# A two-layer hybrid decoder with a routed mixture of experts: the order of the experts' sums between the layers

### Which function is being tuned?

```python
def reference(x, mem, ...):                      # x [1, 512, 1024]
    for l in range(2):
        h = rms_norm(x, norm1_g[l])
        proj = h @ w_in[l]                       # 1024 x 2560
        ...                                      # retention, block-sparse and memory attention
        x = x + concat([y_ret, y_moba, y_mem]) @ w_out[l]
        x = x + hier_moe(rms_norm(x, norm2_g[l]), ...)   # top-1 group of 4, then top-2 of 4 experts

def hier_moe(t, ...):
    out = 0
    for e in range(16):
        hid = silu(t @ w_gate[e]) * (t @ w_up[e])
        out = out + combine[:, e:e+1] * (hid @ w_down[e])   # two weights per token are nonzero
    return out
```

### What was edited?

The loads and the sums of the eight blocks go in the order 0, 2, 1, 4, 3, 6, 5, 7. Three sums are done ahead of the first wait for tile 0's successors (0, 2, 1), then two (4, 3), two (6, 5) and one (7). Each sum is followed by another tile's, apart from the last. The second sum of a tile waits for the first by a count of even blocks, and raises `s_x` by 4 itself where a separate instruction did it after a wait for the sum.

```diff
@@ load_results, GpSimd
-                for q in range(2 * NT):
+                for q in (0, 2, 1, 4, 3, 6, 5, 7):
                     r0 = SEQ * (q % 2) + 128 * (q // 2)
                     pool.dma_start(y_rows[q], y_d[r0:r0 + 128, :]).then_inc(s_yg[q], 16)
@@ VectorE
-            def combine(loaded, t):
-
-                for q in (2 * t, 2 * t + 1):
-                    dv.wait_ge(s_yg[q], loaded)
-                    dv.scalar_tensor_tensor(out=x[:, t, :], in0=y_rows[q], scalar=wtok[:, q % 2, t:t + 1],
-                                            in1=x[:, t, :], op0=ALU.mult, op1=ALU.add).then_inc(s_cmb, 1)
-                    dv.wait_ge(s_cmb, q + 1)
-                    if q % 2:
-                        dv.sem_inc(s_x, 4)
+            SUM_ORDER = (0, 2, 1, 4, 3, 6, 5, 7)
+
+            def combine(loaded, k):
+
+                q = SUM_ORDER[k]
+                t = q // 2
+                dv.wait_ge(s_yg[q], loaded)
+                if q % 2:
+                    dv.wait_ge(s_cmb, t + 1)
+                ins = dv.scalar_tensor_tensor(out=x[:, t, :], in0=y_rows[q], scalar=wtok[:, q % 2, t:t + 1],
+                                              in1=x[:, t, :], op0=ALU.mult, op1=ALU.add)
+                if q % 2:
+                    ins.then_inc(s_x, 4)
+                else:
+                    ins.then_inc(s_cmb, 1)
@@ for t in range(NT):
                     if layer > 0:
-                        combine(layer * 16, t)
+                        for k in ((0, 1, 2), (3, 4), (5, 6), (7,))[t]:
+                            combine(layer * 16, k)
```

### Where does the old version spend its time?

The page is one execution under the profiler, slowest core; times in us unless marked ns, Lnnn a source line. Parts: engine busy times, 40 slices in busy tenths (PEclk is TensorE's granted clock), DMA queues, the critical chain, the costliest instruction groups (busy, mean ns, idle before and its releaser), DMA issues.

```text
span 1148.8 us, 18347 instructions
## 1 busy us (share of the span) xinstructions
PE 1096.2 (95%) x5639; PEld 917.5 (80%) x5639; DVE 900.2 (78%) x1359; ACT 729.8 (64%) x1040; POOL 183.8 (16%) x232
## 2 busy tenths in 40 slices
PE   7999999999999999999789999989999999999994
PEld 6887888888888888888668878878878888888873
DVE  5468767558999999999564877682789999999986
ACT  5635433326898888888454454441378898888870
POOL 1100502001122121221300005100012122121201
PEclk9999999999999999999989999999899999999997
DMA  9522111219999889999763121112499997999976
GB/s 363 161 74 74 61 51 65 92 50 358 375 372 390 331 290 391 380 392 358 284 219 110 58 90 55 66 42 88 143 342 376 381 370 267 355 385 390 381 284 256
DMA packets 121218, 274.81 MB, mean 239 GB/s; under 512 B 13164, under 2 KB 13404, under 8 KB 121024
## 3 DMA queue, kind: packets, MB, share of 16 engines
q1 hardware_dynamic: 106976, 240.25, 56.9%
q0 software_dynamic: 14176, 33.79, 7.9%
HBM read 267.41 MB, written 22.54 MB: 252 GB/s over the span
## 4 chain that ended last, share of the span: by engine, by line
PE 78%; DVE 14%; DMA 3%; issue 3%; ACT 1%; POOL 0%; DVEq 0%; POOLq 0%; SPq 0%; ACTq 0%
PE bank L1593 21%; PE bank L1595 21%; PE bank L1594 21%; PE bank L1964 2%; DVE w_lo L446 2%; PE bank L1625 2%; PE bank L1820 1%; PE bank L1983 1%; PE bank L1761 1%; PE bank L1755 1%; PE bank L1866 1%; DMA xg<-h_scratch,slot_tok 1%; PE bank L1914 1%; DVE proj L1109 1%; DVE w_lo L440 1%
## 5 line engine op out<-in xcount | busy, mean ns | idle before, releaser
L440 DVE TENSOR_TENSOR w_lo<-stage,w_hi 128x1024 fp32r<-128x1024 f32 x244 | 293.4, 1219 | 9.0 <-ACT w_hi L435 1.5
L435 ACT ACTIVATE w_hi<-stage 128x1024 fp32r<-128x1024 f32 x236 | 246.4, 1059 | 42.4 <-PE bank L1595 42.4
L1593 PE MATMUL bank<-w_hi,hT_hi 128*128 128x512 f32 x384 | 156.9, 408 | 4.8 <-DVE hT_lo L1063 3.5
L1595 PE MATMUL bank<-w_hi,hT_lo 128*128 128x512 f32 x384 | 150.6, 392 | 0.0
L1594 PE MATMUL bank<-w_lo,hT_hi 128*128 128x512 f32 x384 | 150.2, 391 | 0.0
L440 DVE TENSOR_TENSOR more_lo<-stage,more_hi 128x1024 fp32r<-128x1024 f32 x124 | 145.9, 1216 | 2.4 <-ACT more_hi L435 1.4
L435 ACT ACTIVATE more_hi<-stage 128x1024 fp32r<-128x1024 f32 x124 | 127.7, 1061 | 14.1 <-PE bank L1595 14.1
L1593 PE MATMUL bank<-w_hi,xgT_hi 128*128 128x512 f32 x264 | 103.4, 392 | 1.1 <-DVE xgT_lo L1427 1.1
L1595 PE MATMUL bank<-w_hi,xgT_lo 128*128 128x512 f32 x264 | 102.9, 390 | 0.0
L1594 PE MATMUL bank<-w_lo,xgT_hi 128*128 128x512 f32 x264 | 102.7, 389 | 0.0
L446 DVE SCALAR_TENSOR_TENSOR w_lo<-stage,g_cols,w_hi 128x512 fp32r<-128x512 f32 x96 | 70.6, 784 | 40.7 <-ACT w_hi L400 38.7
(11 more groups left out here) (284 smaller groups left out, 2052.5 us busy)
## 6 DMA issues: line engine op xcount, KB each, us to landing
stage<-in_w_exp_up SPq DMA_DIRECT2D x124, 512.0 KB, 6.1
stage<-in_w_exp_gate SPq DMA_DIRECT2D x122, 512.0 KB, 6.1
stage<-in_w_exp_down SPq DMA_DIRECT2D x122, 512.0 KB, 5.8
stage<-in_w_in SPq DMA_DIRECT2D x40, 512.0 KB, 6.7
stage<-in_w_out SPq DMA_DIRECT2D x16, 512.0 KB, 3.8
stage<-in_w_mem_kv SPq DMA_DIRECT2D x8, 512.0 KB, 6.7
h_scratch<-act POOLq DMA_DIRECT2D x8, 512.0 KB, 3.1
early<-pair_rows POOLq DMA_DIRECT2D x8, 512.0 KB, 7.3
```

The costliest lines, as they stand in the source:

```text
L435: eng.activation(x_hi[n % NX], src, ACT.Copy).then_inc(s_hi, 1)
L440: eng.tensor_tensor(x_lo[n % NX], src, x_hi[n % NX].bitcast(f32), ALU.subtract).then_inc(s_lo, 1)
L1593: pe.matmul(dst, l_hi, r_hi, start=start, stop=False)
L1595: return pe.matmul(dst, l_lo, r_hi, start=False, stop=stop)
```

### How long did it take before?

| | |
|---|---|
| median of 3 runs | 1151.6 us (1150.5 to 1154.98) |
| profiled execution | 1150.53 us, its span 1148.8 us |
| busy, share of the span | PE 95%, PEld 80%, DVE 78%, ACT 64%, POOL 16% |
| chain that ended last | PE 78%, DVE 14%, DMA 3%, issue 3% |
| granted TensorE clock, mean | 0.985 of full speed |
| VectorE sums between the layers (L1049) | 8 of about 1.28 us, the first at 572.2 us, the last at 588.2 us |
| load of a row block (L599), issue to landing | 4.7 / 9.4 / 14.5 us (least, median, most; includes the last scatter) |

### Did it help?

The edit hardly moved the run time (-0.24%).

The changed kernel took 1147.76 us in the median of 22 runs (1145.61 to 1153.54); in the same comparison the kernel before took 1151.35 us, also in 22 runs (1148.22 to 1155.27). The ratio is 0.9976, with a 95% interval of 0.9967 to 0.9985: some 2.8 us (1.7 to 3.8) faster. The profiled execution took 1147.27 us, its span is 1145.5 us against 1148.8.

The account below looks back on a forecast made before the run. VectorE and the row blocks' landings were taken to set the pace in some 25 us of 1150; VectorE's delay, regained pauses and half the clock gain summed to about -0.4 us, so 1151.2 us, range 1149.4 to 1153.6.

Parts of the forecast that it names:

- the sum (-0.4 us): Whole change, in the stretch of some 25 us between the layers: all terms together about -0.4 us, giving 1151.2 us.
- Tile 0's transposes come 1.8 us later: At tile 0, which now needs the third landing: transposes 1.8 us later, absorbed by TensorE's wait of 3.58 us at tile 3.
- Five sums ahead of tile 0's low parts: VectorE before `split_x(0)`: five sums done 1.9 us later than four were, less one sum of 1.28 us, so 0.6 us behind.
- The pauses give 0.6 to 1.0 us: VectorE's waits for its own result after sums, 1.1 us in three: perhaps 0.6 to 1.0 us gained back.
- the 0.3 later that it stated: Late end of the range for tile 2's `hT_lo`, which releases tile 3's transposes: 0.4 us earlier to 0.3 later.
- The clock gives at most 0.86 us: First products on tile 3: a shorter TensorE wait may keep the clock up, worth at most 0.86 us, half counted.
- The rival: Landings over 1.93 us apart, tile 0's 1.8 us stays, clock costs 2 us: 1155.4 us; slower by over 0.5%, chance 0.03.

### Why was the prediction wrong: the pauses and the landings were mis-sized?

Forecast was 1151.2 us (1149.4 to 1153.6), no measurable change; measured was 1147.76 us, a gain of 0.24%. That little was at stake was right, and the direction of the sum (-0.4 us) too, but it was 2.4 us short.

The main cause of the outcome is the removal of the wait and the separate announcement (a semaphore instruction of its own) behind each tile's second sum. That alone, in the old order of sums and loads, gave a ratio of 0.9978 (0.9966 to 0.9989), where the whole change gives 0.9976. The new order with the old announcement gave 0.9996 (0.9983 to 1.0009). In the profile, an announcing sum kept VectorE for 1.52 us (1.9 at the last tile) to the next instruction's start, and 1.20 us once it raises the semaphore itself. VectorE's end releases the transposes of tile 3, for which TensorE waits 3.58 us, so each such pause reached the end of the stretch. How much of the whole gain this carries is less sure than the ratios look: the runs with the announcement alone had by their records a higher granted clock over the span (0.9870 in the mean against 0.9855), and at equal clock their gain is 1.0 us (0.2 to 1.7), while a second comparison of the changed kernel (0.9973; clock 0.9858 against 0.9854) comes to 2.9 us (2.1 to 3.6) in the same way and the order alone to 0.4 us (-0.3 to 1.2). These are estimates from a fit of time against clock, run by run (0.73 and 0.56 us less for each 0.001 on the two chips). So removing the pauses is shown to be needed for the gain, and to bring about 1 us of it by itself; the rest came only with both parts together.

Point by point:

- *Tile 0's transposes come 1.8 us later, but don't count, since TensorE's wait at tile 3 absorbs it.* Right in kind: they came 0.82 us later (13.80 us behind the memory's transposes against 12.98), and the wait at tile 3 shrank from 3.58 to 1.56 us.
- *Five sums ahead of tile 0's low parts put VectorE 1.9 us behind, 0.6 us after taking off the sum that is then done.* This is the largest error: VectorE reached that point only 0.38 us later (7.27 us behind the first sum against 6.89). The reckoning held the landings where the trace before had them. In the changed kernel's profile the fourth block was in 1.2 us sooner, and the fifth too: at 16.13 us behind the memory's transposes, where 15.44 and a pace of 1.93 make 17.37. At the landings of the kernel before VectorE would have been 1.62 us later, which is the forecast 1.9 less the first pause. A second run of the changed kernel showed the block 0.7 us sooner; over seven profiles the fourth sum starts anywhere from 14.2 to 16.9 us behind the memory's transposes, so one trace could not fix this term, and the range was too narrow for it.
- *The pauses give 0.6 to 1.0 us.* Too little: with the announcement alone exchanged, 1.12 us went (0.32, 0.20 and 0.60). I read 1.1 us of idle time in three waits and took a discount, where nothing had to be discounted. With the new order, a pair of sums costs another 0.23 us less (2.39 against 2.62), since the second no longer waits for the one just in front of it. In the changed kernel the time from the start of tile 0's low parts to tile 3's transposes is 2.47 us shorter (10.78 against 13.25), of which 1.28 is the sum done earlier and 1.19 the pauses and dependences. With 0.31 at the first announcing sum these give 1.5 us. So at tile 3 the forecast was 1.92 - 1.28 and -0.6 to -1.0, where the profile has the same 1.92 - 1.28, -1.24 for the landings and -1.50 for the pauses, together -2.1 us. The forecast's own terms also give 0.4 us earlier to none, not the 0.3 later that it stated.
- *The clock gives at most 0.86 us, and half is counted.* Right in its upper bound, too small in the half. The shorter wait did keep it up: 1.00 granted, 2.4 GHz, where the kernel before fell to 0.72 with part of the stretch at 1.2 GHz. All of the 0.86 us came at the first product on tile 3. The kernel before with TensorE kept busy in its wait gives the price by itself: 0.77 us between tile 3's transposes and the keys' transposes (56.20 against 56.97 us), with a median 1.4 us lower (0.9988, 0.9977 to 0.9999). With the announcement alone the wait was still 2.99 us, the clock fell, and the gain in the median was there all the same, so the clock at tile 3 isn't the main cause.
- *The rival: landings further apart, and a lower clock at both ends.* The landings kept their pace: 1.91 us between the fourth and the fifth in the changed kernel, 1.93 forecast. At tile 0 the clock fell in both kernels, and behind a wait of 3.58 us instead of 2.81 the transposes took 1.97 us instead of 1.58; at tile 3 it stayed up.

The sum at the keys' transposes: -2.09 us at tile 3 and -0.76 behind it make -2.85, close to the -2.8 of the medians. But 1.2 of these 2.09 us are this profile's early landings. At equal landings the profiles explain 1.6 us or so (13.90 us from the fourth sum to tile 3's transposes against 14.77, and 0.76 for the clock), and for the announcement alone 1.15 us against 2.5 (1.3 to 3.9) in the medians. The rest of the whole change, about 1.2 us, would be the landings if they are really sooner in the changed programs, or chance; no run settles that. For the announcement alone the clock over the span, told above, stands for about 1.1 us: the means of its runs and of the kernel before differ by 2.1 us, and by 1.0 at equal clock. In exchange for its savings the order has a cost of its own: the fifth block has to be there before tile 0's low parts. From the fourth sum to tile 3's transposes it takes 13.90 and 14.02 us with it, and 13.62 without it.

What a signal costs can be read from start to start of these sums: 1.19 to 1.20 us where the sum raises its semaphore itself and the next instruction waits for nothing of it, 1.31 us (1.42 with the announcement alone) where the second sum of a tile waits for the first, and 1.52 us with a wait and a separate semaphore instruction. The Trainium skill, in VectorE: DVE Perf Modes, § The DRAIN you can't avoid, found a chain of eight copies as long with a semaphore after each as with one after the last, and says "the semaphore costs nothing extra here". This case's trace agrees for a semaphore that the sum raises itself, as far as 1.19 to 1.20 us show no idle time; it does not for a wait on the sum in front or a separate increment, and there the measurement decides.

### What carries over to other kernels?

An instruction that announces its result should raise the semaphore itself; a wait for the engine's own result followed by a separate increment held the engine's next, independent work up too (0.32 us twice and 0.7 us once here), and on a path that sets the end such pauses count. Where a reordering and a cheaper signal come in one change, run them apart: here the signal alone gave 0.9978 and the order alone 0.9996, since it moved the waiting to a later block. With differences of a few tenths of a per cent, compare the granted clock of the runs as well before the whole ratio is put down to the edit. When a forecast hangs on DMA landings read from one trace, widen its range by how much landings vary between runs, here over 1 us.

### What did the runs show of the hardware that was not expected?

- In this stretch the 1.2 GHz level came behind TensorE's waits of 2.66, 2.81, 2.99, 3.58, 3.63, 4.04, 4.51, 4.92 and 5.98 us at tile 0 or tile 3, and the clock stayed at 2.4 GHz behind those of 2.24, 1.56, 1.14, 0.90 and 0.71 us at tile 3. The Trainium skill, in TensorE: Matmul & The Clock Gate, § What's actually happening, says that idleness lets the clock fall to 1.2 GHz and work brings it back to 2.4; these rows agree.
- With the announcement alone the fall came late: the eight transposes behind the wait of 2.99 us ran at the upper level (1.16 us), and the products from some 1.5 us later at the lower one. In the kernel before, the transposes themselves were slow (1.68 us). The timeline of TensorE shows it:

```profile
592.84 1.16 PE L1628 MATMUL bank<-con,x 128*128 128x128 f32 x8 [2.99 <-DVE hT_lo L1066]
593.76 0.47 PE L1596 MATMUL bank<-w_hi,hT_hi 128*128 128x512 f32 x1
594.07 0.40 PE L1597 MATMUL bank<-w_lo,hT_hi 128*128 128x512 f32 x1
594.30 0.60 PE L1598 MATMUL bank<-w_hi,hT_lo 128*128 128x512 f32 x1
594.70 0.63 PE L1596 MATMUL bank<-w_hi,hT_hi 128*128 128x512 f32 x1
```

- The pause behind the last announcing sum was 0.61 us where the two others were 0.23 or 0.24, in each of the four profiles that had the separate announcement. No run tells why.
- One 128 x 128 product of the float32 identity with itself counts as two matmuls in the trace, of 0.12 us each: 24 calls gave 48 rows in 5.52 us, 12 gave 24 in 2.84.
